# The fourth weight sum of a group: a GpSimd addition in SBUF in place of an accumulating transfer

**Trace summary.** The page is one execution under the profiler, slowest core; times in us unless marked ns, Lnnn a source line. Parts: engine busy times, 40 slices in busy tenths (PEclk is TensorE's granted clock), DMA queues, the critical chain, the costliest instruction groups (busy, mean ns, idle before and its releaser), DMA issues. The chain is left out here.

```text
span 1663.6 us, 29190 instructions
## 1 busy us (share of the span) xinstructions
PE 1603.0 (96%) x11718; PEld 1529.3 (92%) x11718; DVE 1394.4 (84%) x1872; ACT 795.7 (48%) x1175; POOL 234.4 (14%) x231
## 2 busy tenths in 40 slices
PE   5999999999999999999999999999978899999997
PEld 4899999999999999999999999998978788888885
DVE  6669999999999999999999999999766575663358
ACT  5555454554554545545545545454544454232240
POOL 0101101101111011011111110111222002610000
PEclk9999999999999999999999999999989999999998
DMA  5666867767677676676676676766788954434232
GB/s 159 171 143 163 177 139 166 174 146 175 157 172 171 142 178 161 138 180 159 162 181 146 169 174 141 169 145 162 208 221 216 331 174 146 164 102 152 92 111 101
DMA packets 295558, 271.88 MB, mean 163 GB/s; under 512 B 11697, under 2 KB 252497, under 8 KB 294497
## 3 DMA queue, kind: packets, MB, share of 16 engines
q1 hardware_dynamic: 278288, 203.95, 42.9%
q0 software_dynamic: 17136, 66.07, 20.6%
HBM read 190.26 MB, written 21.00 MB: 127 GB/s over the span
## 5 line engine op out<-in xcount | busy, mean ns | idle before, releaser
L862 PE MATMUL ps<-xh,whl 128*128 128x256 f32 x3136 | 898.1, 286 | 29.1 <-ACT nu L684 16.7
L863 PE MATMUL ps<-xl,whl 128*128 128x256 f32 x3136 | 890.7, 284 | 0.0
L864 PE MATMUL ps<-xh,whl 128*128 128x256 f32 x3136 | 890.6, 284 | 0.0
L607 ACT ACTIVATE whl<-raw 128x1024 fp32r<-128x1024 f32 x392 | 415.3, 1061 | 590.5 <-PE ps L864 459.6
L1091 DVE TENSOR_TENSOR whl<-raw,whl 128x1024 fp32r<-128x1024 f32 x448 | 564.7, 1261 | 101.2 <-ACT whl L607 83.5
L862 PEld LDWEIGHTS ps<-xh,whl 128*128 128x128 f32 x3136 | 603.2, 192 | 33.2 <-ACT nu L684 17.5
L863 PEld LDWEIGHTS ps<-xl,whl 128*128 128x128 f32 x3136 | 603.4, 192 | 0.2 <-issue 0.2
L864 PEld LDWEIGHTS ps<-xh,whl 128*128 128x128 f32 x3136 | 602.9, 192 | 0.0
L1186 DVE SCALAR_TENSOR_TENSOR c_tiles<-ps,taps,c_tiles 128x511 f32<-128x511 f32 (+14 forms) x480 | 350.5, 730 | 6.9
L862 PE MATMUL ps<-whl,yh 128*128 128x512 f32 x464 | 180.6, 389 | 0.3 <-DVE yl L1363 0.3
L864 PE MATMUL ps<-whl,yl 128*128 128x512 f32 x464 | 180.5, 389 | 0.0
(11 more groups left out here) (191 smaller groups left out, 1357.1 us busy)
## 6 DMA issues: line engine op xcount, KB each, us to landing
raw<-in_w_in_dram SPq DMA_DIRECT2D x224, 512.0 KB, 5.4
raw<-raw POOLq DMA_DIRECT2D x112, 512.0 KB, 4.9
raw<-in_w_out_dram SPq DMA_DIRECT2D x64, 512.0 KB, 3.6
probs<-forget_sums_dram SPq DMA_DIRECT2D x16, 256.0 KB, 7.2
attn_rows_dram<-tiles SPq DMA_DIRECT2D x16, 256.0 KB, 3.7
conv_rows_dram<-c_tiles SPq DMA_DIRECT2D x16, 256.0 KB, 7.2
gate_rows_dram<-tiles SPq DMA_DIRECT2D x16, 256.0 KB, 4.9
cin<-conv_rows_dram SPq DMA_DIRECT2D x16, 256.0 KB, 3.3
```

The costliest lines, as they stand in the source:

```text
L607: nc.scalar.activation(w_high(n), source(n), ACT.Copy).then_inc(high_done, 1)
L862: nc.tensor.matmul(o, ah, bh, start=start, stop=False, skip_group_check=True)
L863: nc.tensor.matmul(o, ah, bl, start=False, stop=False, skip_group_check=True)
L864: return nc.tensor.matmul(o, al, bh, start=False, stop=True, skip_group_check=True)
```

**Timings so far.**

| what | value |
|---|---|
| median of 3 runs | 1664.21 us (1662.56 to 1666.98) |
| the profiled execution's own time | 1665.44 us |
| its span in the profile | 1663.6 us |
| PE (TensorE matmul) busy | 1603.0 us (96%) |
| DVE (VectorE) busy | 1394.4 us (84%) |
| ACT (ScalarE) busy | 795.7 us (48%) |
| POOL (GpSimd) busy | 234.4 us (14%) |
| software DMA queue, share of 16 engines | 66.07 MB, 20.6% |
| median landing of the 112 accumulating transfers | 4.9 us, 512 KB each |

**Computes.**

```python
D_MODEL, SEQ, W_CONV, W_ATTN, HEAD_DIM, N_HEADS = 2048, 512, 2048, 2048, 128, 16

def reference(x, w_in, b_in, w_dw, b_dw, g_conv_norm, b_conv_norm, w_out, b_out, g_post, b_post):
    z = jnp.einsum("bsd,de->bse", x, w_in) + b_in
    glu_val, glu_gate, gate_c, q, k, v, f_logit, gate_a = _split_columns(z)
    y_conv = _conformer_conv(glu_val, glu_gate, w_dw, b_dw, g_conv_norm, b_conv_norm)  # 31 taps, layer norm, silu
    y_conv = y_conv * jax.nn.silu(gate_c)
    y_attn = _forgetting_attention(q, k, v, f_logit)       # causal softmax attention with forget gates
    y_attn = y_attn * jax.nn.silu(gate_a)
    sub = jnp.einsum("bse,ed->bsd", jnp.concatenate([y_conv, y_attn], -1), w_out) + b_out
    return _layer_norm(DN_ALPHA * x + sub, g_post, b_post)
```

**Modification.** The fourth sum of each group is added by a GpSimd instruction that reads two blocks from SBUF and writes the sum to SBUF. Its semaphore is one counter that goes up by 1 in each group, and those that waited for the transfer's semaphore wait for the counter. The wait ahead of the sum, its operands and its place in GpSimd's order stay.

```diff
--- before.py
+++ after.py
@@ -272,7 +272,7 @@
                                                           sem("dw_loaded"))
         block_in = {block: [sem(f"{name}_in{p}") for p in range(2)]
                     for block, name in ((B11, "b11"), (B12, "b12"), (B22, "b22"), (B21, "b21"))}
-        t3_in, t4_in = [sem(f"t3_in{p}") for p in range(2)], [sem(f"t4_in{p}") for p in range(2)]
+        t3_in, t4_done = [sem(f"t3_in{p}") for p in range(2)], sem("t4_done")
         out_in = [sem(f"out_in{n}") for n in range(3)]
         cum_stored, bias_loaded = sem("cum_stored"), sem("bias_loaded")
         y_stored, c_stored = sem("y_stored"), [sem(f"c_stored{p}") for p in range(2)]
@@ -328,7 +328,7 @@
                     sp.wait_ge(low_done, at(g - 2, 4) + 1)
                 load_block(g, B11, 0, 0)
                 if g >= 2:
-                    sp.wait_ge(t4_in[g % 2], parity(g - 2))
+                    sp.wait_ge(t4_done, g - 1)
                 load_block(g, B12, 0, 1)
                 if g >= 1:
                     sp.wait_ge(low_done, at(g - 1, 1) + 1)
@@ -438,7 +438,7 @@
                 store_cent(j)
             sp.wait_ge(low_done, at(g - 1, 4) + 1)
             load_out(0)
-            sp.wait_ge(t4_in[(g - 1) % 2], parity(g - 1))
+            sp.wait_ge(t4_done, g)
             load_out(1)
             sp.wait_ge(low_done, at(g, 1) + 1)
             sp.wait_ge(t1_done, g + 1)
@@ -514,8 +514,8 @@
 
                 pool.wait_ge(low_done, at(g, 6) + 1)
                 pool.wait_ge(block_in[B21][g % 2], parity(g))
-                nc.gpsimd.dma_start(raw[:, ring(g, SUM), :], raw[:, ring(g, B21), :], accum_op=ALU.add) \
-                  .then_inc(t4_in[g % 2], 16)
+                nc.gpsimd.tensor_tensor(raw[:, ring(g, SUM), :], raw[:, ring(g, SUM), :], raw[:, ring(g, B21), :], ALU.add) \
+                  .then_inc(t4_done, 1)
 
             def masks(i):
 
@@ -595,7 +595,7 @@
                 elif m == 3:
                     act.wait_ge(block_in[B22][g % 2], parity(g))
                 elif m == 4:
-                    act.wait_ge(t4_in[g % 2], parity(g))
+                    act.wait_ge(t4_done, g + 1)
                 elif m == 5:
                     act.wait_ge(t1_done, g + 1)
                 elif m == 6:
```

**Forecast.** It took TensorE to bound the kernel before and VectorE after: 3 us added against 2.3 us idle in three groups leaves 0.7 to 1.3 us, 11 to 21 over 16 rounds; taking 14 gave 1678 us, range 1664 to 1692.

**Effect.** Run time went up by 1.2%.

The changed kernel takes 1685.99 us (median of 4 runs, 1685.6 to 1686.27) against 1664.69 us for the kernel before beside it: a ratio of 1.0123, 95% interval 1.0107 to 1.014, or 21.3 us more.

The account below looks back on a forecast made before the run.

Parts of the forecast that it names:

- The hold: A VectorE instruction reading two SBUF tiles waits for GpSimd's new addition, estimated at 2.3 us; low part held 0.9 to 1.0 us.
- about 1 us for all three kinds of group: VectorE's delay behind GpSimd's addition, taken as equal in each kind of group: 3 us more in three groups.
- 2.3 us of idle time in a round: VectorE's idle time in the 66.6 us of three groups, from 6.84 us in 200, set against the 3 us added.
- 0.7 to 1.3 us of excess in a round: VectorE's excess over three groups: 0.7 us if all idle time can be used, 1.3 if a quarter can't.
- the sum's 11 to 21 us: Time added by VectorE's excess over 16 rounds of three groups.
- the 14 us chosen: The added time picked from 11 to 21 us over 16 rounds, giving 1678 us.
- VectorE's order of work is the bound: With 3 us more in three groups against 2.3 us idle, VectorE replaces TensorE as the bound.
- The way to the other side: PSUM work covers more of the addition, hold 0.7 us or less, time stays 1664 us; chance of within 0.3%: 0.23.

**Why the prediction was right, and where its terms were off.**

The main cause: GpSimd's new addition runs for 2.4 us and reads SBUF, and it holds up a VectorE instruction that reads two SBUF tiles until it has ended. In each group that is the low part of one weight tile (VectorE's subtraction of the rounded high part from the weights): in three successive groups these took 2.18, 1.68 and 2.00 us in place of 1.22, together 2.2 us more in a round of three groups, which serves one attention head. VectorE was busy for 193 of every 200 us already and became the bound: a round went from 65.84 to 67.24 us, and 15 rounds make up 21.0 of the 21.3 us lost.

**The hold, and what sets its size.** The prediction took it from one place in the trace before, in which a larger GpSimd addition had held a VectorE subtraction to 1.78 us in place of 0.69. That was right, and the runs bear it out from three sides: with the transfer kept and only the addition put in, the low parts were as long (mean 1330 ns, against 1323 with the change and 1221 before); with GpSimd filling the same tiles with zeros for 2.3 us, which reads nothing, they took their usual 1220 ns and the time was 1661.21 us; and with the addition cut into quarters VectorE got in between them and the time was 1666.09 us, as before. The Trainium skill says in its page "SBUF — State Buffer", section "SBUF: two separate sides", that an operation of VectorE with two SBUF inputs and a GpSimd operation that reads SBUF take the shared port pair in turn, each for its whole instruction; the 2.00 us low part, the unheld one beside the fills and the run in quarters all agree. In its section "Who interferes with whom" it says that a VectorE instruction with at most one SBUF input, outside the modes that use both ports, does not contend; the taps, which read PSUM and one SBUF tile, at 1.51 us within the addition, agree.

**The mis-sized terms.** The prediction put the hold at about 1 us for all three kinds of group, 3 us in a round, from the timeline of one kind. It was 0.96, 0.46 and 0.78 us, 2.2 in all. A low part starts 1.10, 0.59 and 0.91 us before the addition ends: the kinds differ in how much PSUM work VectorE has ahead of it, and in the third kind the addition itself first waits for a VectorE subtraction and takes 2.79 us in place of 2.40.

Against the hold the prediction set 2.3 us of idle time in a round, which it took to be 66.6 us long (the trace shows 65.84), and of which 1.7 to 2.3 us could be used. Only some 0.6 us was: VectorE's idle time in 200 us went from 6.84 to 4.76 us, which is from 2.2 to 1.6 us in a round. Before the change VectorE waited for ScalarE's high parts three times in a round, 0.5 us each (19.3 us in 38 waits in 800 us). One of the three was for a high part that had itself waited for TensorE, the bound; it is gone with the change, and it is all that could be used (12.0 us in 24 waits are left). The other two, 0.47 and 0.53 us, VectorE makes itself: it forms a sum of weights, ScalarE then makes that sum's high part in 1.06 us, and VectorE waits for it, however late it runs. One wait of the first kind (timelines of ScalarE and VectorE, kernel before) and one of the second (kernel after):

```profile
662.43 1.06 ACT L607 ACTIVATE whl<-raw 128x1024 fp32r<-128x1024 f32 x1 [1.81 <-PE ps L864]
...
663.53 1.23 DVE L1091 TENSOR_TENSOR whl<-raw,whl 128x1024 fp32r<-128x1024 f32 x1 [0.57 <-ACT whl L607]
```

```profile
677.61 1.06 ACT L607 ACTIVATE whl<-raw 128x1024 fp32r<-128x1024 f32 x1 [2.33 <-DVE raw L1109]
...
678.70 1.23 DVE L1091 TENSOR_TENSOR whl<-raw,whl 128x1024 fp32r<-128x1024 f32 x1 [0.47 <-ACT whl L607]
```

What else is idle, some 0.6 us in a round, are gaps of about 0.04 us between instructions, before the taps above all, and they stay too.

The two errors work against each other, and that the time came out inside the range is in part luck. 3.0 less 2.3 to 1.7 gave 0.7 to 1.3 us of excess in a round. With the measured hold alone put right it would have been 0.5 us at most, 8 us in 16 rounds; with the usable idle time alone put right, 2.4 us, 38 us in 16 rounds. With both, 2.2 less 0.6 gives 1.6, and the rounds show 1.4. So the loss is at the upper end of the sum's 11 to 21 us, and the 14 us chosen were a third too few.

**That VectorE's order of work is the bound** was argued from busy shares and is shown by a run without any GpSimd addition: VectorE was given one more subtraction of 0.82 us in each group, and the kernel took 1690.69 us, with the same waits of TensorE. TensorE waits for the low part of q, which opens the scores of a head and which VectorE reaches late in its order: 8.1 us in 12 waits with the change, 8.3 us in 12 with the lengthened VectorE, none before. Behind the rounds, where the groups of gates run, VectorE's busy time grew as well, from 166.42 us in the 200 us from 1080 us on before to 176.55 us in those from 1100 us on after, and no time was lost there (590.8 and 590.4 us from the last low part of q to the end), which fits a VectorE that has room.

**The way to the other side** that the prediction named was a hold of 0.7 us or less in a group, which idle time was to take up whole. The mean hold came out at 0.73 us, nearly that, and the loss was full: the idle time was set too high there as well. What idle time could take was about 0.6 us in a round: with the addition cut into quarters the holds of a round were 0, 0.19 and 0.50 us, and nothing was lost.

**What stays open.** With both the addition and the transfer the kernel took 1696.56 us, 10 us more than with the addition alone; weight loads that come later are the likely reason, but only a sum of waits speaks for it. With the fills of zeros, and no transfer, it took 1661.21 us against 1665.36 us for the kernel before, and that difference, which lies behind the rounds, isn't explained.

**What to carry to other kernels.**

Work given to an idle GpSimd is not free for VectorE if it reads SBUF: look at which VectorE instructions fall within it, and count as held those that read two SBUF tiles. Where it can't be placed beside work from PSUM, cut it into short instructions, since VectorE gets in between two of them: with quarters of 0.74 us no hold in a round was longer than 0.50 us. And before idle time is set against a cost, take off the waits that the engine causes itself through another engine's reply, and the small gaps between instructions; what can be used is a wait that goes back to the engine that is the bound. Here a busy share of 96.6% had room for 0.6 us in a round, not for 2.2.

**What the runs showed of the hardware.**

A GpSimd addition of 128x1024 from SBUF took 2.39 us at the least, against 1.22 us for the same shape on VectorE, and 2.79 us where a VectorE subtraction of two SBUF tiles was running when it started, in one group of three: the hold works both ways. In quarters it took 3.8 to 4.2 us from first start to last end, since GpSimd then waited for the low part in between; TensorE waited for nothing there, so that cost no time. A GpSimd fill of the same shape took 0.95 us and held up no low part (mean 1220 ns beside it).
